# Twelve products of zeros ahead of the first projection, and newly drawn orders of loads, low parts and attention steps, in a hybrid attention layer on eight cores

## The chip, the cores and the metric

One Trainium2 chip, 8 cores. Every core runs the same program on its own 64 queries. The metric is the device time in microseconds (us) of the slowest core.

## The reference, cut to what matters

One layer with 512 tokens of width 1024, in float32. A pre-norm and one input projection feed three attention branches; their gated outputs go through one output projection and are added to the input.

```python
h = rms_norm(x, g_in)
(q_a, k_a, v_a, q_idx, k_idx, w_idx, z_a,
 c_q, c_kv, k_rope, z_b, q_m, z_m) = jnp.split(h @ w_in, offsets, axis=-1)
# A: 6 heads; an indexer picks 128 keys for each query, ALiBi, causal by chunks of 64
score = einsum('bqh,bqhk->bqk', w_idx, relu(einsum('bqhd,bkd->bqhk', q_idx, k_idx)))
_, idx = lax.top_k(where(admissible, score, -inf), 128)
# B: 6 heads of 96; q = rms_norm(c_q) @ w_uq, kv = rms_norm(c_kv) @ w_ukv, rotary part, mask by chunks
# M: 4 heads over 256 memory tokens; k, v = rms_norm(mem) @ w_mk, @ w_mv
y = concatenate([y_a * silu(z_a), y_b * silu(z_b), y_m * silu(z_m)], -1)
x = x + y @ w_out
```

## The kernel before, in words

Each core computes the keys and values of all 512 tokens, since its queries may see them, and the queries, gates and output of its own 64 tokens. There is no traffic between the cores.

A product in float32 is made of parts: each operand is split into a high part, a copy into the fp32r type, and a low part, the rest after subtraction. A projection with keys takes three products (high by high, high by low, low by high). For the own tokens `own` holds the high part in 64 columns and the low part in 64 others, so two products do. Small products that take plain float32 (transposes, folds, sums, scores) are issued as they are; each shows as two PE instructions where it is not a transpose.

The input weights come in 48 chunks, 8 for each of six rounds: 0 to 7 the key latent, 8 to 15 the keys of A with the indexer, 16 to 23 the queries and values of A, 24 to 31 the gates, 32 to 39 the memory, 40 to 47 the output. Chunk c is 128 rows of the round's weights. The step `weights.c` appears on several engines: SyncE issues its load, ScalarE copies the high part (`w_hi`), and VectorE or GpSimd subtracts for the low part (`w_lo`). PE's step `p.c.part` multiplies with chunk c; a chunk has one to three parts, each going to its own banks. Six raw buffers and four high buffers are used in turn, in the order of the loads. The load of the chunk at place n waits until PE is done with the chunk at place n-6, and ScalarE's copy until PE is done with the chunk at place n-4.

The whole kernel follows five orders written out by hand, one for each of SyncE's loads, GpSimd, ScalarE, VectorE and PE. An engine takes its steps strictly in this order, so a step that waits holds all behind it. Semaphores tie the engines together; the orders decide only who is served first. Any order in which no two engines wait for each other gives the same result.

Steps that matter below:
- `x.k` (high and low part of the normed input's k-th 128 rows), `sq.k` and `add.k` (its squares, added up for the norm), `x_sum.0` (their sum over rows on PE), `own.0` and `own_scale.0` (the own tokens), `own_sum.0` (their norm, from rows of x that are loaded for it), `inadm.0` (distances loaded, and the marks of keys that a query may not see).
- `evac_ckv`, `c_sum`, `b_kv.t`, `kn.t`, `vb.t`, `k_sums.t`, `k_scale.t`, `b_T.h`: the keys and values of B from the latent, tile by tile, their norms, and the transposes of head h into `kbT`. `k_scale.t` writes `k_nat`.
- `b_q`, `b_q_sum`, `b_q_squares`, `b_q_T`: the queries of B. VectorE's `b_q_sum.0` writes `q_n`, and `b_q_T` transposes it into `qbT`.
- `rel.j`, `score.0`, `topk.0` to `topk.15`, `distances.0`: the indexer's scores, 16 rounds of max and replace on VectorE, and the bias of branch A.
- `S.u`, `T.u`, `PV.u` for the units 0 to 2 (B), 3 to 5 (A), 6 and 7 (M): scores with softmax, transpose of the probabilities, product with the values. `S.0` on PE waits for the copy of `b_q_T` and of all `b_T`.
- `z_sum.n`, `scale_gates`, `y`, `y_split`: gates (SiLU), gated outputs and their split. `x_add` adds the input, `evac_out` writes the result.
- `mem.k`, `mem_sum.0`: the memory tokens, transposed for the product, and by rows for their norm.

Before its order PE runs three products of zeros, of 512, 512 and 128 columns (`WARM_UP`), which are of the same kind as the new ones. In the profile an engine's work on a tile stands at the line of the helper: L634 is every copy of ScalarE, L848 every low part of VectorE, L1121 every transpose, L1344 the scores of B.

## Time and profile before

| | us |
|---|---|
| median of 3 runs | 163.01 |
| lowest, highest | 161.73, 163.17 |
| profiled execution | 161.51 |
| its span (core 7, the slowest) | 159.7 |
| spans of the 8 cores | 154.9 to 159.7 |
| PE busy on core 7 | 143.5 |
| VectorE, ScalarE, GpSimd busy | 107.9, 107.5, 74.9 |

The profile is of one execution. Its span runs from the first to the last instruction of the slowest core, and its device time is 1.8 us longer. PE is the matmul engine, DVE is VectorE, ACT is ScalarE, POOL is GpSimd, SP is SyncE, which issues the loads. Times in the rows are in us from the start of the span unless they are said to be ns. PEclk is the granted clock of PE as a share of 2.4 GHz.

### The profile page before, as it was taken

What the parts mean: (1) busy time and instruction counts of PE and PEld (TensorE: products, weight loads), DVE (VectorE), ACT (ScalarE), POOL (GpSimd) and SP (SyncE); (2) the same over time, 40 slices, a digit from 0 to 9 for tenths busy, and PEclk for the clock granted to TensorE, in tenths of its full rate; (3) what the DMA queues carried; (4) which work ended last, traced back from release to release, by engine and by line L of the source; (5) the groups of instructions that cost most, each with busy time, mean ns of one, the idle gap of its engine ahead of it and who ended that gap; (6) DMA issues with size and microseconds to landing.
All of it is one profiled execution on the core that took longest, in us unless ns stands there. A gap on an engine that the chain in (4) does not pass through costs nothing.

```text
span 159.7 us, 2167 instructions; the slowest of 8 cores (154.9 to 159.7 us)
## 1 busy us (share of the span) xinstructions
PE 143.5 (90%) x670; PEld 114.8 (72%) x670; DVE 107.9 (68%) x206; ACT 107.5 (67%) x182; POOL 74.9 (47%) x68
## 2 busy tenths in 40 slices
...
GB/s 87 230 318 296 324 344 308 273 272 41 218 105 262 102 188 263 155 249 123 129 4 17 281 95 2 124 263 289 239 79 142 242 142 240 158 0 158 107 0 66
DMA packets 11101, 27.69 MB, mean 173 GB/s; under 512 B 2257, under 2 KB 3537, under 8 KB 10961
## 3 DMA queue, kind: packets, MB, share of 16 engines
...
q10 hardware_dynamic: 144, 0.11, 0.2%
...
## 4 chain that ended last, share of the span: by engine, by line
PE 67%; DMA 11%; DVE 9%; SPq 4%; ACT 3%; POOL 3%; issue 2%; DVEq 0%; ACTq 0%
DMA w_raw<-in_w 11%; PE bank L1151 10%; PE bank L1148 10%; PE bank L1149 10%; PE bank L1121 7%; PE bank L1141 7%; PE bank L1139 7%; PE bank L1344 2%; DVE score L998 2%; DVE top L997 2%; SPq L511 2%; PE bank L1311 1%; PE bank L1382 1%; ACT w_hi L634 1%; PE bank L1377 1%
## 5 line engine op out<-in xcount | busy, mean ns | idle before, releaser
L563 POOL TENSOR_TENSOR w_lo<-w_raw,w_hi 128x1024 fp32r<-128x1024 f32 (+2 forms) x17 | 36.7, 2165 | 44.6 <-ACT w_hi L634 44.5
L634 ACT ACTIVATE w_hi<-w_raw 128x1024 fp32r<-128x1024 f32 (+2 forms) x40 | 40.0, 1009 | 20.3 <-DMA w_raw<-in_w 10.1
L848 DVE TENSOR_TENSOR w_lo<-w_raw,w_hi 128x1024 fp32r<-128x1024 f32 (+2 forms) x23 | 28.4, 1241 | 10.8 <-ACT w_hi L634 10.8
L1148 PE MATMUL bank<-w_hi,hT_hi 128*128 128x480 f32 (+1 forms) x64 | 24.8, 387 | 0.0
L1149 PE MATMUL bank<-w_hi,hT_lo 128*128 128x480 f32 (+1 forms) x64 | 24.7, 386 | 0.0
L1151 PE MATMUL bank<-w_lo,hT_hi 128*128 128x480 f32 (+1 forms) x64 | 24.6, 385 | 0.0
L1139 PE MATMUL bank<-w_hi,own 128*128 128x512 f32 (+3 forms) x48 | 19.3, 404 | 1.2 <-ACT w_hi L634 1.2
L1141 PE MATMUL bank<-w_lo,own 128*128 128x512 f32 (+3 forms) x48 | 17.0, 368 | 0.6 <-DVE w_lo L848 0.6
L1151 PEld LDWEIGHTS bank<-w_lo,hT_hi 128*128 128x128 f32 x64 | 13.4, 209 | 1.1
L1148 PEld LDWEIGHTS bank<-w_hi,hT_hi 128*128 128x128 f32 x64 | 13.4, 209 | 1.0
L1149 PEld LDWEIGHTS bank<-w_hi,hT_lo 128*128 128x128 f32 x64 | 13.4, 209 | 1.0
L1139 PEld LDWEIGHTS bank<-w_hi,own 128*128 128x128 f32 x48 | 9.8, 204 | 3.6 <-issue 2.4
L1141 PEld LDWEIGHTS bank<-w_lo,own 128*128 128x128 f32 x48 | 9.6, 200 | 3.3 <-DVE w_lo L848 1.4
L997 DVE MAX8 top<-score 128x8 f32<-128x512 f32 x16 | 11.0, 689 | 0.2
L998 DVE MATCH_REPLACE8 score<-top,score 128x512 f32<-128x512 f32 x16 | 10.8, 676 | 0.0
L1158 PE MATMUL bank<-hT_hi,w_key_hi 128*128 128x512 f32 x8 | 4.1, 506 | 5.0 <-ACT hT_hi L634 4.9
L1121 PE MATMUL bank<-tab,k_nat 128*96 128x128 f32 x24 | 6.2, 421 | 2.5 <-DVE q_n L1014 2.2
L1148 PE MATMUL bank<-w_hi,mT_hi 128*128 128x512 f32 x16 | 7.3, 455 | 0.0
L1121 PEld LDWEIGHTS bank<-tab,k_nat 128*96 128x96 f32 x24 | 4.1, 196 | 3.9 <-DVE k_nat L952 2.7
L1139 PE MATMUL bank<-w_hi,yT 128*128 128x512 f32 x16 | 6.8, 422 | 0.0
L1072 DVE TENSOR_REDUCE row_max<-bank 128x1 f32<-128x512 f32 (+1 forms) x5 | 2.9, 583 | 5.4 <-PE bank L1344 4.2
L1151 PE MATMUL bank<-w_lo,mT_hi 128*128 128x512 f32 x16 | 6.4, 400 | 0.1
...
## 6 DMA issues: line engine op xcount, KB each, us to landing
w_raw<-in_w SPq DMA_DIRECT2D x24, 512.0 KB, 5.2
...
memT_raw<-in_memT SPq DMA_DIRECT2D x1, 1024.0 KB, 7.2
mem_nat<-in_mem SPq DMA_DIRECT2D x1, 1024.0 KB, 6.1
...
```

The source lines that it names most:

```text
L563: nc.gpsimd.tensor_tensor(lo_of(c), raw_of(c), hi_of(c).bitcast(F32), ALU.subtract).then_inc(lo_pool_ready, 1)
L634: return nc.scalar.activation(dst, src, func, **kw)
L848: return nc.vector.tensor_tensor(dst, src, hi.bitcast(F32), ALU.subtract)
L997: then(nc.vector.max(top8[:, :], score[:, :]))
L998: score_steps[0] = mark(nc.vector.match_replace(score[:, :], top8[:, :], score[:, :], MARK))
L1121: return nc.tensor.transpose(dst, src, ident[0:n, 0:n])
L1139: nc.tensor.matmul(bank, stationary, hi[:, cols], start=(k == 0), stop=False)
L1141: return closes(key, nc.tensor.matmul(bank, stationary, lo[:, cols], start=False, stop=(k == KC - 1)))
L1148: nc.tensor.matmul(bank, t_hi[:, k, tile(t)], hi[:, cols], start=(k == 0), stop=False)
L1149: nc.tensor.matmul(bank, t_lo[:, k, tile(t)], hi[:, cols], start=False, stop=False)
L1151: return closes(key, nc.tensor.matmul(bank, t_hi[:, k, tile(t)], lo[:, cols], start=False, stop=(k == KC - 1)))
L1158: nc.tensor.matmul(bank, hi[:, cols], hT_hi[:, k, :], start=(k == 0), stop=False)
```

## The change

Two things. PE's order begins with twelve steps `warm.0` to `warm.11`, each a product of zeros with 256 columns in plain float32 into bank 1, ahead of `p.0.0`. And all five orders are replaced by new ones with the same steps. The diff, cut to what is spoken of:

```diff
     LOADS: """
-        weights.6 own_sum.0 weights.5 weights.0 weights.1 weights.7 x.0 own.0 weights.3 x.1 weights.4 weights.8
-        weights.2 weights.9 weights.10 x.2 x.5 x.3 inadm.0 weights.11 x.7 x.4 x.6 weights.12 tab.0 weights.13
...
-        weights.22 weights.21 mem.0 weights.23 weights.24 weights.25 weights.26 weights.28 weights.27 weights.29
-        mem_sum.0 weights.30 weights.31 weights.34 weights.33 weights.32 x_own.0 weights.35 weights.36
+        weights.1 weights.6 weights.3 weights.8 weights.5 x.0 weights.0 x.3 x.1 weights.7 x.2 weights.4 own.0
+        inadm.0 x.4 x.6 x.5 weights.2 u_split.0 own_sum.0 x.7 weights.9 weights.10 tab.0 weights.11 weights.12
...
+        weights.22 mem.0 weights.21 weights.23 weights.24 weights.25 weights.26 mem_sum.0 weights.28 weights.27
+        weights.29 x_own.0 weights.30 weights.31 weights.34 weights.33 weights.32 weights.35 weights.36
     GPSIMD: """
-        clear.0 own_sum.0 weights.10 weights.14 x_sum.0 weights.16 c_sum.0 ka_sums.0 k_sums.0 weights.21
-        cq_sum.0 k_sums.1 weights.23 k_sums.2 weights.26 k_sums.3 weights.24 q_T.0 b_q_sum.0 weights.28
-        weights.29 q_sum.0 mem_sum.0 weights.32 weights.35 weights.37 distances.0 weights.38 weights.39
-        distances.1 distances.2 weights.40 weights.42 km_sums.0 weights.47
+        clear.0 own_sum.0 x_sum.0 weights.11 c_sum.0 k_sums.0 ka_sums.0 cq_sum.0 k_sums.1 k_sums.2 k_sums.3
+        weights.24 b_q_sum.0 mem_sum.0 weights.28 q_T.0 weights.30 weights.31 q_sum.0 weights.33 weights.37
+        distances.0 distances.1 distances.2 km_sums.0
     SCALAR: """
-        rel.2 rel.3 weights.23 kn.1 vb.1 weights.24 kn.2 vb.2 weights.26 kn.3 vb.3 mem.0 mem.1 mem.2 mem.3 b_q.0
-        weights.25 evac_q.0 b_q_sum.0 evac_q.1 weights.28 b_T.0 q_T.0 b_T.1 b_T.2 b_q_T.0 b_T.3 b_T.4 ka_T.0
-        b_T.5 evac_va.0 evac_va.1 evac_va.2 evac_va.3 ka_T.1 weights.27 weights.29 S.0 mem_sum.0 weights.30
-        weights.31 weights.34 weights.33 T.0 ka_T.2 weights.32 evac_z.0 evac_z.1 weights.35 S.1 weights.37
-        weights.36 z_sum.0 weights.38 weights.39 z_sum.1 S.2 weights.41 evac_mem.0 km_squares.0 T.1 weights.40
...
+        weights.22 kn.3 vb.3 mem.0 rel.2 mem.1 mem.2 mem.3 b_q.0 weights.21 rel.3 ka_T.0 weights.24 ka_T.1 b_T.0
+        weights.23 b_T.1 b_T.2 b_T.3 weights.26 b_T.4 ka_T.2 evac_q.0 b_T.5 evac_q.1 b_q_sum.0 evac_va.0
+        evac_va.1 weights.25 evac_va.2 mem_sum.0 q_T.0 weights.28 b_q_T.0 evac_va.3 weights.27 weights.29
+        weights.30 S.0 weights.31 weights.34 T.0 weights.33 weights.32 evac_z.0 evac_z.1 weights.35 z_sum.0 S.1
+        weights.37 weights.36 z_sum.1 weights.38 weights.39 S.2 weights.41 T.1 weights.40 S.3 S.4 evac_mem.0
     VECTOR: """
-        gains.0 weights.6 weights.5 weights.0 weights.1 weights.7 own_scale.0 x.0 weights.3 own.0 x.1 add.1
-        weights.4 weights.8 weights.2 weights.9 inadm.0 add.2 x.2 x.3 add.3 weights.11 x.4 add.4 add.5 x.5 x.6
...
-        k_sums.0 weights.20 ka_scale.0 rel.2 cq_sum.0 rel.3 k_sums.1 k_scale.0 weights.22 score.0 topk.0
-        k_sums.2 topk.1 k_scale.1 topk.2 k_sums.3 topk.3 k_scale.2 mem.0 topk.4 topk.5 k_scale.3 b_q_sum.0
-        weights.25 b_q_squares.0 topk.6 mem.1 mem.2 topk.7 topk.8 S.0 topk.9 weights.27 topk.10 q_sum.0 topk.11
+        gains.0 weights.1 weights.6 weights.3 weights.8 x.0 weights.5 weights.0 x.1 weights.7 add.1 x.2 x.3
+        weights.4 inadm.0 own_scale.0 add.2 x.4 own.0 add.3 x.5 weights.2 x.6 add.4 u_split.0 add.5 add.6 x.7
...
+        k_sums.3 mem.0 rel.2 k_scale.1 mem.1 k_scale.2 mem.2 mem.3 k_scale.3 rel.3 weights.21 score.0 topk.0
+        weights.23 topk.1 topk.2 weights.26 topk.3 b_q_sum.0 b_q_squares.0 topk.4 weights.25 topk.5 topk.6
+        topk.7 topk.8 weights.27 weights.29 S.0 q_sum.0 topk.9 topk.10 topk.11 weights.34 weights.32 topk.12 S.1
+        topk.13 weights.35 topk.14 topk.15 distances.0 weights.36 S.2 weights.39 weights.38 S.3 S.4 weights.41
     TENSOR: """
-        p.0.0 p.1.0 p.8.0 p.8.1 p.8.2 p.9.0 p.9.1 p.9.2 p.10.0 p.2.0 p.3.0 p.10.1 p.10.2 p.11.0 p.11.1 p.4.0
-        p.5.0 p.6.0 p.7.0 p.11.2 p.12.0 p.12.1 p.12.2 c_sum.0 x_sum.0 p.13.0 p.13.1 p.13.2 p.14.0 p.15.0 p.14.1
...
-        score.0 p.21.0 p.21.1 b_kv.2 p.21.2 p.22.0 b_kv.3 p.22.1 p.23.0 p.23.1 b_q.0 p.22.2 p.23.2 b_q_sum.0
-        b_T.0 q_T.0 b_T.1 b_T.2 b_q_T.0 b_T.3 b_T.4 ka_T.0 b_T.5 ka_T.1 S.0 p.24.0 p.24.1 p.25.0 p.25.1 q_sum.0
+        warm.0 warm.1 warm.2 warm.3 warm.4 warm.5 warm.6 warm.7 warm.8 warm.9 warm.10 warm.11 p.0.0 p.1.0 p.8.0
+        p.8.1 p.2.0 p.3.0 p.8.2 p.4.0 p.5.0 p.6.0 p.7.0 p.9.0 p.9.1 x_sum.0 p.9.2 p.10.0 c_sum.0 p.10.1 p.10.2
...
+        ka_T.1 b_T.0 score.0 b_T.1 p.21.0 b_T.2 p.21.1 b_T.3 p.21.2 b_T.4 ka_T.2 p.22.0 p.23.0 b_T.5 p.22.1
+        b_q_sum.0 p.23.1 p.22.2 p.23.2 b_q_T.0 q_T.0 p.24.0 p.25.0 p.26.0 S.0 p.24.1 p.25.1 p.26.1 q_sum.0
+        p.27.0 p.28.0 p.27.1 p.28.1 p.29.0 p.29.1 T.0 S.1 p.30.0 p.30.1 PV.0 p.31.0 p.31.1 p.32.0 z_sum.0 p.32.1
+        p.33.0 p.34.0 p.35.0 p.33.1 p.34.1 p.35.1 z_sum.1 S.2 p.36.0 p.36.1 p.37.0 p.37.1 S.3 T.1 S.4 p.38.0
...
                 if kind == "p":
                     project(*index)
+                if kind == "warm":
+                    nc.tensor.matmul(psum[1][:, 0:256], zeros[:, 0:P], zeros[:, 0:256], start=True, stop=True)
```

Of the low parts, `weights` 10, 14, 16, 21, 23, 26, 29, 32, 35, 38, 39, 40, 42 and 47 move from GpSimd's order to VectorE's, and 11, 30, 31 and 33 from VectorE's to GpSimd's.

## Rows read from the trace of the kernel before

**Rows 1.** Span and mean granted clock of a core.
```profile
core 5: 154.9 us, clock 0.930
core 7: 159.7 us, clock 0.880
```
**Rows 2.** The page's busy time: us, share of the span, instructions.
```profile
PE 143.5 (90%) x670; PEld 114.8 (72%) x670; DVE 107.9 (68%) x206; ACT 107.5 (67%) x182; POOL 74.9 (47%) x68
```
**Rows 3.** Timeline of PE, core 7, 0 to 24: start, us, instructions.
```profile
1.44 3.91 PE L1194 MATMUL bank<-zeros 128*128 128x512 f32 x6 [1.44 <-DVE zeros L879]
10.23 0.77 PE L1158 MATMUL bank<-hT_hi,w_key_hi 128*128 128x512 f32 x1 [4.88 <-ACT hT_hi L634]
...
16.18 0.79 PE L1141 MATMUL bank<-w_lo,own 128*128 128x512 f32 x1 [0.64 <-DVE w_lo L848]
```
**Rows 4.** Windows: stretch, length, busy us by engine, PEclk, DMA share, GB/s; cores 7, 7, 0.
```profile
8.00:10.00 2.00, 0.00 (x0) 0.00 (x0) 1.43 (x5) 2.00 (x8) 0.88 (x2) 0.58 1.08 298
...
21.00:22.00 1.00, 1.00 (x5) 0.80 (x3) 0.65 (x1) 0.86 (x2) 1.00 (x1) 0.52 0.98 324
...
19.00:20.00 1.00, 1.00 (x5) 0.85 (x4) 0.00 (x0) 1.00 (x3) 1.00 (x1) 0.63 1.00 346
```
**Rows 5.** Chain of waits, core 7: a product of 480, one of 512 columns.
```profile
18.21 0.40 PE bank L1151
...
106.39 0.24 PE bank L1141
```
**Rows 6.** Timeline of PE, core 7 (two rows) and core 5.
```profile
86.89 1.18 PE L1291 MATMUL bank<-q_nat,tab 128*128 128x288 f32 x4
90.30 1.06 PE L1121 MATMUL bank<-tab,k_nat 128*96 128x128 f32 x4 [2.22 <-DVE q_n L1014]
...
88.69 0.61 PE L1121 MATMUL bank<-tab,k_nat 128*96 128x128 f32 x4 [2.20 <-DVE q_n L1014]
```
**Rows 7.** Score products of B: ns min/median/max, first and last start; cores 5, 7.
```profile
L1344 PE MATMUL bank<-kbT,qbT x12: 590/592/667, 96.3 to 118.7; 97*128 97x512 f32 x12
...
L1344 PE MATMUL bank<-kbT,qbT x12: 590/592/786, 100.9 to 123.7; 97*128 97x512 f32 x12
```
**Rows 8.** Timeline of ScalarE, core 7: high part of the first big weights.
```profile
13.38 1.25 ACT L634 ACTIVATE w_hi<-w_raw 128x1256 fp32r<-128x1256 f32 x1 [0.85 <-DMA w_raw<-in_w]
```
**Rows 9.** Timeline of VectorE, core 7: `own`'s low part and `inadm`.
```profile
10.99 0.69 DVE L848 TENSOR_TENSOR own<-own_raw,own 128x512 fp32r<-128x512 f32 x1
...
21.36 1.08 DVE L987 TENSOR_SCALAR inadm<-ndist 128x512 f32<-128x512 f32 x1 [2.25 <-DMA ndist<-in_ndist]
```
**Rows 10.** Loads on the page: count, KB each, median us to landing.
```profile
w_raw<-in_w SPq DMA_DIRECT2D x24, 512.0 KB, 5.2
...
memT_raw<-in_memT SPq DMA_DIRECT2D x1, 1024.0 KB, 7.2
mem_nat<-in_mem SPq DMA_DIRECT2D x1, 1024.0 KB, 6.1
```
**Rows 11.** Timeline of ScalarE, core 7, 90 to 122.
```profile
90.92 1.06 ACT L634 ACTIVATE w_hi<-w_raw 128x1024 fp32r<-128x1024 f32 x1 [2.03 <-DMA w_raw<-in_w]
...
93.48 0.88 ACT L634 ACTIVATE qamT<-bank 64x320 f32<-64x320 f32 x2 [1.02 <-PE bank L1311]
...
96.46 0.55 ACT L634 ACTIVATE qbT<-bank 96x192 f32<-96x192 f32 x2 [0.27 <-PE bank L1121]
...
106.86 1.05 ACT L634 ACTIVATE mem_nat<-mem_nat 128x1024 f32<-128x1024 f32 x1
...
121.08 1.28 ACT L634 ACT_TABLE_LOAD   x1
```
**Rows 12.** Groups on the page: busy us, mean ns of one, idle before.
```profile
L563 POOL TENSOR_TENSOR w_lo<-w_raw,w_hi 128x1024 fp32r<-128x1024 f32 (+2 forms) x17 | 36.7, 2165 | 44.6 <-ACT w_hi L634 44.5
...
L848 DVE TENSOR_TENSOR w_lo<-w_raw,w_hi 128x1024 fp32r<-128x1024 f32 (+2 forms) x23 | 28.4, 1241 | 10.8 <-ACT w_hi L634 10.8
...
L997 DVE MAX8 top<-score 128x8 f32<-128x512 f32 x16 | 11.0, 689 | 0.2
```

More of the change, by code:

```diff
@@ L95 @@
+        weights.24 b_q_sum.0 mem_sum.0 weights.28 q_T.0 weights.30 weights.31 q_sum.0 weights.33 weights.37
+        distances.0 distances.1 distances.2 km_sums.0
     """,
     SCALAR: """
-        weights.6 own_sum.0 weights.5 weights.0 weights.1 weights.7 sq.0 x.0 weights.3 own.0 x.1 weights.4 sq.1
-        weights.8 weights.2 weights.9 weights.10 x.2 sq.2 x.3 sq.3 weights.11 x.4 sq.4 sq.5 x.5 x.6 x.7
-        weights.12 sq.6 sq.7 evac_ckv.0 weights.13 weights.14 weights.15 weights.16 weights.18 evac_q_idx.0
@@ L105 @@
[L105 to L108 removed]
+        weights.1 weights.6 weights.3 weights.8 weights.5 sq.0 x.0 weights.0 x.1 weights.7 sq.1 x.2 x.3
@@ new lines @@
+        weights.4 sq.2 sq.3 x.4 own.0 sq.4 x.5 weights.2 x.6 sq.5 u_split.0 sq.6 own_sum.0 x.7 sq.7 weights.9
+        evac_ckv.0 weights.10 weights.11 weights.12 weights.13 weights.14 vb.0 kn.0 weights.15 weights.16 kn.1
+        vb.1 u_split.1 weights.18 evac_q_idx.0 evac_wc.0 evac_ka.0 evac_ka.1 sq_ka.0 wc_T.0 q_idx_T.0 sq_ka.1
+        weights.17 evac_ka.2 evac_ka.3 sq_ka.2 sq_ka.3 kn.2 vb.2 weights.19 kidx_T.0 weights.20 rel.0 rel.1
+        weights.22 kn.3 vb.3 mem.0 rel.2 mem.1 mem.2 mem.3 b_q.0 weights.21 rel.3 ka_T.0 weights.24 ka_T.1 b_T.0
@@ L109 @@
+        weights.44 S.6 weights.47 T.6 y_split.1 S.7 weights.45 T.7 weights.46 y_split.2 evac_high.0 evac_high.1
+        evac_high.2
     """,
     VECTOR: """
[L111 to L114 removed]
@@ L115 @@
-        k_sums.0 weights.20 ka_scale.0 rel.2 cq_sum.0 rel.3 k_sums.1 k_scale.0 weights.22 score.0 topk.0
-        k_sums.2 topk.1 k_scale.1 topk.2 k_sums.3 topk.3 k_scale.2 mem.0 topk.4 topk.5 k_scale.3 b_q_sum.0
-        weights.25 b_q_squares.0 topk.6 mem.1 mem.2 topk.7 topk.8 S.0 topk.9 weights.27 topk.10 q_sum.0 topk.11
-        mem.3 weights.30 weights.34 weights.33 weights.31 topk.12 S.1 topk.13 topk.14 topk.15 distances.0
-        weights.36 S.2 weights.41 S.3 scale_gates.0 y.0 S.4 km_sums.0 weights.43 y_split.0 S.5 km_scale.0
@@ L120 @@
-        scale_gates.1 weights.44 S.6 y.1 S.7 y_split.1 scale_gates.2 weights.45 y.2 weights.46 y_split.2
-        evac_out.0 evac_out.1 evac_out.2
+        gains.0 weights.1 weights.6 weights.3 weights.8 x.0 weights.5 weights.0 x.1 weights.7 add.1 x.2 x.3
+        weights.4 inadm.0 own_scale.0 add.2 x.4 own.0 add.3 x.5 weights.2 x.6 add.4 u_split.0 add.5 add.6 x.7
+        add.7 weights.9 evac_ckv.0 weights.10 x_sum.0 c_sum.0 weights.12 weights.13 weights.14 k_sums.0
+        weights.15 weights.16 k_sums.1 u_split.1 weights.18 wc_T.0 q_idx_T.0 weights.17 kidx_twice.0 kr_rotate.0
@@ new lines @@
+        ka_sums.0 weights.19 kidx_T.0 cq_sum.0 k_scale.0 k_sums.2 weights.20 rel.0 rel.1 ka_scale.0 weights.22
+        k_sums.3 mem.0 rel.2 k_scale.1 mem.1 k_scale.2 mem.2 mem.3 k_scale.3 rel.3 weights.21 score.0 topk.0
+        weights.23 topk.1 topk.2 weights.26 topk.3 b_q_sum.0 b_q_squares.0 topk.4 weights.25 topk.5 topk.6
+        topk.7 topk.8 weights.27 weights.29 S.0 q_sum.0 topk.9 topk.10 topk.11 weights.34 weights.32 topk.12 S.1
+        topk.13 weights.35 topk.14 topk.15 distances.0 weights.36 S.2 weights.39 weights.38 S.3 S.4 weights.41
```

25 lines of the change are left out of this document (11 added, 14 removed).

## The prediction

> **What bounds the kernel now.** First read the spans of the cores, since the time is that of the slowest: core 7 runs 159.7 us, core 5 runs the same program in 154.9 [rows 1]. Then the page's busy times: PE is busy 90% of core 7's span [rows 2]. So nearly all of the span is PE work, and only three things can move it: time in which PE idles, time in which its clock is low, and work added to it. The reader should look for these, in order of time.
>
> The timeline of PE begins with the three warm-up products (six instructions, 1152 columns in 3.91 us), then PE idles until the first real product at 10.23, and has steady work only from 16.18 [rows 3]. The granted clock falls to half between 8 and 10 us and comes back between 21 and 22 on core 7, between 19 and 20 on core 0 [rows 4]. In the chain of waits a product of 480 columns then costs 0.40 us, which is 1.2 GHz, and one of 512 columns costs 0.24 us later, at 2.4 GHz [rows 5].
>
> The second loss is at 88. After `b_q_sum.0` PE waits 2.22 us on core 7 for VectorE's `q_n`, as `b_q_sum.0` is queued on VectorE behind `topk.5` and `k_scale.3`; core 5 has the same wait (2.20) [rows 6]. Core 7's clock falls there to 1.2 GHz, core 5's does not. From the end of this wait to the first score product of branch B core 7 takes 10.6 us (90.30 to 100.9), core 5 takes 7.6 (88.69 to 96.3) [rows 6, 7]; from there to the end they take 58.8 and 58.6. So the low clock costs core 7 3.2 us, and the wait 2.2.
>
> **The start.** The twelve products have 12 x 256 = 3072 columns of the same kind as the warm-up's. By its 3.91 us for 1152 [rows 3] they take 10.4 us at 1.2 GHz and 5.2 at 2.4, and so end at 15.8 or at 10.5. At the fast end they lie wholly in the idle time before 10.23 and cost nothing; at the slow end the six products of `p.0.0` and `p.1.0`, some 2.6 us, run until 18.4, 1.2 us past the moment that I find next.
>
> That moment is `p.8.0`, which now comes after two key products and needs the low part of `own`. The bytes ahead of and with `own` are 2356 KB in the new order of loads. The first big weights had the same 2356 KB in the old one and landed at 13.38 [rows 8]. VectorE now does `inadm.0` before `own_scale.0`, so it also waits for the 256 KB of distances: at about 300 GB/s [rows 4] 0.9 us, to 14.2. Then come 1.08 for `inadm` [rows 9] and three steps of `own` (scaling on VectorE, copy on ScalarE, subtraction on VectorE) at about 0.69 each [rows 9]: `p.8.0` starts at some 17.3, against steady work from 16.18 and one product done before it. That is 1.5 us later. PE has then idled for some 4 us, as the two key products need about the time from 10.2 to 13 for their data, as now. In the trace the clock of core 7 fell between 8 and 10, so at the latest 4.7 us behind the end of the warm-up at 5.35 [rows 3, 4]. So I take it that the clock falls again before 17.3: the products are spent before the wait that matters. At half clock until as long after as in core 7 the start costs +1.5; with core 0's earlier return (2.7 us of steady work at half less, so 1.4) it costs +0.1. I take **+0.8**. If the clock holds, 5.8 us at half become 2.9 and the start gives -1.4, of which 0.4 goes to `p.9.0`. Its weights have 5224 KB ahead and with them, 2868 KB more than landed by 13.38; at the 324 GB/s of [rows 4] they are there at 22.5, and the copy (1.25) and a subtraction of as much or more follow, to some 25.3. So the low end is -1.0.
>
> The Trainium skill, page "TensorE: Matmul & The Clock Gate", section "Why this matters for your kernels", advises keeping TensorE busy and avoiding idle gaps between bursts of matmuls. By its rule of a warm-up the half clock at the start would be gone; the trace's own fall after the first warm-up says that what counts is whether work follows. The first makes the sum 1.8 lower, the second is my sum.
>
> **The wait at 88.** The new order puts all four `k_scale` ahead of `topk.0`, and `b_q_sum.0` on VectorE after `topk.3`, with twelve pieces of projection and the transposes on PE beside it. From the score to `q_n` VectorE has four `topk` (0.69 twice each), two low parts of 1.2 and `b_q_sum` (about 1.9), so some 10 us [rows 12]; PE has some 12 us of work before it asks for `q_n` (27 products of three chunks' shares at 0.18 or more, six groups of four transposes at 0.61 or less, the 1.18 of `b_q_sum`, and 18 products more). The wait goes: **-2.2**, and with it the low clock over thin transposes: **-3.2**.
>
> **What is late next.** `S.0` needs `b_q_T`'s copy on ScalarE. Ahead of that copy ScalarE now has `mem_sum.0`, `q_T.0` and `weights.28`. SyncE issues the memory rows when `b_T.5` is done, and `weights.28` only after `p.22.2`. Let zero be the end of `p.22.2`. `p.22.1`, `b_q_sum`, `p.23.1` and `p.22.2` take about 4.5 us of PE (three times six products of 384 columns, 0.18 each by the 0.24 of 512 [rows 5], and 1.18 [rows 6]); the memory rows, 6.1 us to land [rows 10], are there at 1.6. `mem_sum` is two pieces of 1.05 [rows 11], to 3.7; `q_T` 0.88, to 4.6; `weights.28` lands at 5.2 by the median [rows 10], its copy takes 1.06, to 6.3; `b_q_T` 0.55, to 6.8 [rows 11]. That ScalarE does stand waiting for this very load shows in the trace: 2.03 us of idle before it [rows 11]. PE meanwhile has `p.23.2` (1.1), `b_q_T` and `q_T` (0.6 and 1.2, from 0.61 for four transposes [rows 6] and twice the 0.55 us of ScalarE at least), and `p.24.0` to `p.26.0` (six of 0.24): 4.3 in all. `S.0` waits **+2.5**. If the load lands in 4 us it is 1.9, and if in 7.2, as the transposed memory did [rows 10], it is 4.5; with no load in the way it is nothing. Queued behind the waiting `S.0` on PE are `p.24.1` to `p.26.1`, and behind their end the loads of 30, 31 and 34. A pause like this lowered core 7's clock but not core 5's. Dense work follows here: the clock returned after 3 us of it on core 0 and 5.8 on core 7, so a fall costs 1.5 to 2.9, no fall nothing. I take **+1.0**.
>
> **The rest.** Fourteen low parts go from GpSimd to VectorE and four the other way, a net ten more at 1.24 us mean for VectorE against 2.2 for GpSimd [rows 12]. VectorE's new stretch from the score to the distances has about 36 us of work: 16 `topk` of 1.4, seven low parts of up to 1.2, and about 5 for the rest; PE has some 40 beside it by my count of its products, waits and all. I cost it at nothing; were that cover gone, each us of VectorE would be one of `S.3`'s. GpSimd takes `weights.30` and `weights.31`, each about 1 us longer than VectorE, and ScalarE copies `weights.30` ahead of `S.0`'s exponential, for which `T.0` waits. Bounds: 0 (PE behind anyhow) and 1.5; a gain is excluded, since both engines only get later. ScalarE also gets `S.1` between `z_sum.0` and `z_sum.1`, which splits SiLU and Exp: two more table loads of 1.28 [rows 11], 2.6 us on an engine that is 67% busy, and ahead of `S.2`. They lie beside `p.36` and `p.37`. I take **+0.4** for all of it. The Trainium skill, "ScalarE: Activation LUTs", section "Rules for kernel authors", says to finish one table set before switching. This speaks against the new order; with its 2.7 us a switch the two would be 5.4 of ScalarE, and the sum perhaps 2 us higher. The trace shows the loads at 1.28 with no gap behind.
>
> Sum: 0.8 - 2.2 - 3.2 + 2.5 + 1.0 + 0.4 = -0.7. The profiled run took 161.51 (span 159.7, 1.8 around it), so 160.8; the median of the three runs, 163.01, is 1.5 above the profiled one: **162.3 us**.
>
> **The rivals.** (1) *The warmed clock holds to `p.8.0`.* Against it speaks the fall at 8 to 10, for it that core 7 flipped late and that PE's pause is a little shorter. The start gives -1.0 instead of +0.8: 160.5. (2) *`S.0` does not wait*, as the memory rows and `weights.28` land early or PE is behind. Without 2.5 and 1.0: 158.8; with (1) also, 157.0. (3) *Slower: the wait at `S.0` takes the place of the one at 88 and is longer.* The landing of 7.2 makes it 4.5 (+2.0), and the clock falls for as long as it does now (3.2 instead of 1.0, +2.2): 166.5. It decides for slower by 1% once the wait and its clock together cost over 5.8 us instead of 3.5. For it: ScalarE's 2.03 us of idle before this load. (4) *The change doesn't do what it says*: `k_scale.3` still comes late, since four roots of GpSimd are in a row before it, and PE waits there as now, with the start unchanged: 163.0.
>
> **How the numbers follow.** Forecast 0.34, (1) 0.20, (2) 0.17, (3) 0.18, (4) 0.11. A measurement here can tell about 1%: below 161.4 is faster, above 164.6 slower. The forecast's own spread of 1 us puts a fifth of it below 161.4 and a tenth above: faster 0.07 + 0.20 + 0.16 = 0.43, same 0.24 + 0.09 = 0.33, slower 0.24. The likeliest case alone is 161 to 163.6; signs are mixed, so the range goes from (1) with (2) to (3): 157.0 to 166.5.
>
> **What would show it.** In the profile after: the warm products at 0.85 or 0.43 us each and their end; the clock before the first L1139, and its start near 17.3; no wait of `b_T` on `q_n` or `k_nat`; an idle of PE before the first L1344 of about 2.5, with ScalarE's `w_hi` waiting for a DMA ahead of the copy to `qbT`; the clock after it; four table loads instead of two. I am wrong if the clock holds at the start or if loads land in 2 us rather than 5.

## The result and the profile after

The changed kernel is slower. Over five runs of each, side by side, it took 166.89 us (166.12 to 167.47) against 161.73 (160.40 to 163.17) before: ratio 1.034, 95% interval 1.027 to 1.041. A second comparison on another chip gave 1.037 (1.026 to 1.048). The ratios and intervals, here and below, leave out executions in which the cores of one die ran at a lower clock and over 1% longer than the others. The forecast was 162.3 us with a range of 157.0 to 166.5, so the time lies just outside it and the move has the other sign. The profiled execution took 166.12 us, of which the span is 163.2 on core 1, the slowest; that answers to the 161.51 and 159.7 before. So of the 4.6 us between the two, 3.5 lie in the spans and 1.1 outside them (2.9 us against 1.8).

First the spans, against [rows 1]:

```profile
core 1: 163.2 us, clock 0.930
...
core 7: 158.2 us, clock 0.942
```

The fastest core has lost 3.3 us against before, the slowest 3.5. The page's busy times, against [rows 2]:

```profile
PE 144.5 (89%) x694; PEld 115.1 (71%) x694; DVE 119.8 (73%) x216; ACT 109.2 (67%) x184; POOL 54.5 (33%) x58
```

PE has 24 instructions more, the twelve warm products. VectorE took 11.9 us of work over and GpSimd lost 20.4. Now the timeline of PE on core 1 up to the first products of `own`, against [rows 3] (start, us, what ran, and in brackets the idle time before it and who ended it):

```profile
1.44 3.92 PE L1196 MATMUL bank<-zeros 128*128 128x512 f32 x6 [1.44 <-DVE zeros L881]
5.20 5.35 PE L1202 MATMUL bank<-zeros 128*128 128x256 f32 x24
11.63 0.50 PE L1160 MATMUL bank<-hT_hi,w_key_hi 128*128 128x512 f32 x1 [1.09 <-ACT w_key_hi L636]
...
13.65 0.40 PE L1164 MATMUL bank<-hT_lo,w_key_hi 128*128 128x512 f32 x1
18.55 0.80 PE L1141 MATMUL bank<-w_hi,own 128*128 128x512 f32 x1 [4.50 <-DVE own L850]
```

The warm products end at 10.55, at 0.45 us a step of two instructions, which is 2.4 GHz. They do warm the two key products, whose instructions start 0.23 us apart from 12.96 on. Then nothing comes for 4.5 us. The windows of the same core (length, busy us of PE, its weight loads, VectorE, ScalarE, GpSimd, then PEclk, DMA share, GB/s) show what is left of the warmth, against [rows 4]:

```profile
16.00:18.00 2.00, 0.00 (x0) 0.00 (x0) 2.00 (x4) 1.31 (x3) 0.00 (x0) 1.00 1.04 328
18.00:20.00 2.00, 1.46 (x4) 1.26 (x5) 2.00 (x5) 2.00 (x5) 0.00 (x0) 0.64 1.00 351
20.00:22.00 2.00, 2.00 (x6) 1.66 (x6) 2.00 (x3) 1.31 (x3) 0.00 (x0) 0.50 0.96 289
22.00:24.00 2.00, 2.00 (x10) 1.67 (x9) 1.75 (x4) 2.00 (x4) 0.76 (x2) 1.00 1.00 314
```

The wait of [rows 6] on `q_n` is gone. In its place stands this, in PE's timeline and in ScalarE's, core 1, against [rows 7, 11]:

```profile
98.11 0.39 PE L1143 MATMUL bank<-w_lo,own 128*128 128x512 f32 x1
102.13 3.75 PE L1348 MATMUL bank<-kbT,qbT 97*128 97x512 f32 x4 [3.63 <-ACT qbT L636]
...
113.57 0.65 PE L1123 MATMUL bank<-tab,prob 128*128 128x128 f32 x4 [1.25 <-ACT prob L816]
```
```profile
96.21 1.06 ACT L636 ACTIVATE mem_nat<-mem_nat 128x1024 f32<-128x1024 f32 x1 [0.60 <-DMA mem_nat<-in_mem]
...
98.31 0.86 ACT L636 ACTIVATE qamT<-bank 64x320 f32<-64x320 f32 x2
100.30 1.06 ACT L636 ACTIVATE w_hi<-w_raw 128x1024 fp32r<-128x1024 f32 x1 [1.13 <-DMA w_raw<-in_w]
101.38 0.55 ACT L636 ACTIVATE qbT<-bank 96x192 f32<-96x192 f32 x2
...
111.70 1.06 ACT L636 ACTIVATE w_hi<-w_raw 128x1024 fp32r<-128x1024 f32 x1 [2.59 <-DMA w_raw<-in_w]
112.67 0.76 ACT L816 ACTIVATE prob<-bank,neg_max,q_scale 128x512 f32<-128x512 f32 x1
...
120.12 1.28 ACT L636 ACT_TABLE_LOAD   x1
...
122.03 1.28 ACT L816 ACT_TABLE_LOAD   x1
```

`qbT`'s copy is ready to run and stands behind `weights.28`, whose load ScalarE awaits for 1.13 us, as the prediction had it; 3.75 us for four instructions is 1.2 GHz. At 111.70 the same happens again: the exponential of `S.0` stands behind the copy of `weights.30`, which waits 2.59 us for its load, and `T.0` waits 1.25.

To account for the time, I take every core's windows between fixed points of the work and the median over the eight cores (us).

| kernel | idle to first `own` | idle from there to 80 | idle 80 to `S.0` | idle `S.0` to `S.3` | idle behind | PE busy | span |
|---|---|---|---|---|---|---|---|
| before | 7.3 | 0.7 | 3.0 | 0.2 | 5.3 | 141.9 | 158.4 |
| the change | 7.1 | 0.1 | 3.6 | 2.1 | 4.8 | 143.7 | 160.7 |
| the change again | 6.9 | 0.9 | 3.9 | 1.8 | 5.0 | 140.7 | 160.2 |

Between the two slowest cores (7 before, 1 after) the sum is: warm products +5.2, idle +2.5, all other PE work -4.2 since less of it runs at half clock, together +3.5, the difference of the spans. So the change did buy back half clock. The products of zeros themselves fill time in which PE would have idled; what is paid is the first product of `own`, at 18.55 instead of 14.77, and the waits behind it. `S.3` starts at 128.6 in the median core, against 126.9.

The rows of this table come from two chips. From the first `own` to 80 the median PEclk is 0.89 before and 0.91 after on the first chip, and 0.96 in the repeat on the second. In the executions timed beside the repeat the median core of the kernel before has a span of 155.5 us, not 158.4, and that of the change 160.7. So there the change loses some 5 us in the median core, and not the 2 that the table's last column shows.

### The profile page after: what moved, and what is told of

Its sections match the earlier page's. It is cut to its first block, busy times and chain, and to the rows that moved or that the text cites. A ratio compares the mean times of both kernels' runs of the same rounds, so it can differ in the third digit from the quotient of the medians.

```text
span 163.2 us, 2217 instructions; the slowest of 8 cores (158.2 to 163.2 us)
## 1 busy us (share of the span) xinstructions
PE 144.5 (89%) x694; PEld 115.1 (71%) x694; DVE 119.8 (73%) x216; ACT 109.2 (67%) x184; POOL 54.5 (33%) x58
## 4 chain that ended last, share of the span: by engine, by line
PE 67%; DVE 14%; DMA 8%; ACT 4%; issue 3%; SPq 2%; DVEq 0%; ACTq 0%
PE bank L1150 10%; PE bank L1153 10%; PE bank L1151 10%; PE bank L1141 6%; PE bank L1143 5%; PE bank L1123 5%; DMA xT_raw<-in_xT 4%; DVE w_lo L850 4%; DMA w_raw<-in_w 4%; PE bank L1348 3%; PE bank L1381 3%; DVE score L1000 2%; DVE top L999 2%; DVE hT_lo L853 2%; ACT w_hi L636 2%
## 5 line engine op out<-in xcount | busy, mean ns | idle before, releaser
L850 DVE TENSOR_TENSOR w_lo<-w_raw,w_hi 128x1024 fp32r<-128x1024 f32 (+2 forms) x33 | 42.1, 1292 | 13.0 <-ACT w_hi L636 12.8
L1151 PE MATMUL bank<-w_hi,hT_lo 128*128 128x480 f32 (+1 forms) x64 | 24.0, 376 | 0.0
L1153 PE MATMUL bank<-w_lo,hT_hi 128*128 128x480 f32 (+1 forms) x64 | 23.9, 373 | 0.0
L565 POOL TENSOR_TENSOR w_lo<-w_raw,w_hi 128x1024 fp32r<-128x1024 f32 (+2 forms) x7 | 15.8, 2267 | 15.4 <-ACT w_hi L636 15.4
L1143 PE MATMUL bank<-w_lo,own 128*128 128x512 f32 (+3 forms) x48 | 17.5, 377 | 0.2
L1153 PEld LDWEIGHTS bank<-w_lo,hT_hi 128*128 128x128 f32 x64 | 12.9, 202 | 1.0
L1348 PE MATMUL bank<-kbT,qbT 97*128 97x512 f32 x12 | 7.5, 760 | 3.6 <-ACT qbT L636 3.6
L542 POOL TENSOR_SCALAR ssx<-ssx 128x1 f32<-128x1 f32 (+1 forms) x2 | 0.6, 288 | 27.9 <-ACT x_rows L636 20.2
L586 POOL TENSOR_SCALAR kss<-kss,krss 128x6 f32<-128x6 f32 x4 | 2.6, 638 | 20.3 <-DVE krot L869 20.3
L1348 PEld LDWEIGHTS bank<-kbT,qbT 97*128 97x128 f32 x12 | 2.6, 234 | 6.5 <-ACT qbT L636 4.0
```

The source lines that it names most:

```text
L565: nc.gpsimd.tensor_tensor(lo_of(c), raw_of(c), hi_of(c).bitcast(F32), ALU.subtract).then_inc(lo_pool_ready, 1)
L850: return nc.vector.tensor_tensor(dst, src, hi.bitcast(F32), ALU.subtract)
L1143: return closes(key, nc.tensor.matmul(bank, stationary, lo[:, cols], start=False, stop=(k == KC - 1)))
L1151: nc.tensor.matmul(bank, t_lo[:, k, tile(t)], hi[:, cols], start=False, stop=False)
L1153: return closes(key, nc.tensor.matmul(bank, t_hi[:, k, tile(t)], lo[:, cols], start=False, stop=(k == KC - 1)))
L1348: ins = nc.tensor.matmul(bank[:, :], qbT[0:BD + 1, h, :], kbT[0:BD + 1, h, :], start=(n == 0), stop=(n == 1))
```

## The experiments

Eighteen kernels, one of them the change again, each against the kernel before on the same chip. The steps moved are written as in the five orders. The first four:

**No warm products.**
```diff
-        warm.0 warm.1 ... warm.11 p.0.0 p.1.0 p.8.0
+        p.0.0 p.1.0 p.8.0
```


> The changed kernel without the twelve products. Theory 1 (three waits of PE in the new orders, for the own tokens at 14 us, for the copy of b_q_T at 98 us and for the exponential at 112 us, cost more than the removed wait at 88 gave): the clock falls in the wait for the own tokens whether or not PE was warmed, so the time stays within 1 us of the changed kernel's 166.9. Theory 2 (the twelve products themselves cost, by delaying the first projection or by the clock that they spend): 1.5 to 3 us faster than the changed kernel, and the first key product starts before 11 us instead of at 11.6.

**The warm products alone**, in the kernel before.
```diff
-        p.0.0 p.1.0 p.8.0
+        warm.0 warm.1 ... warm.11 p.0.0 p.1.0 p.8.0
```


> The kernel before with the twelve products and nothing else. They end at 10.6 us, where the first key product starts at 10.2 to 10.5 on most cores. Theory 1: harmless; if the clock holds over the 1 to 3 us of waits for the first big chunk, the half clock from 16 to 22 us is gone and the kernel is 1 to 2.5 us faster than before, else the same. Theory 2: 1 us or more slower than before.

**The start as before**, with `b_kv.0` and `b_kv.1` back to back.
```diff
+        (all queues up to p.12.2 in the old order) c_sum.0 x_sum.0 b_kv.0 b_kv.1 p.13.0
```


> The changed kernel with the orders of before up to chunk 12 on all engines (u_split.0 moved up, the low part of chunk 10 back on GpSimd and that of 11 back on VectorE), the twelve products kept. Theory 1: PE's steady work begins at 16 instead of 18.6 us, the start costs 2 to 3 us, so 164 us. Theory 3 (VectorE's ten more low parts are what costs, all over the kernel): within 1 us of the changed kernel.

**`b_q_T` first on ScalarE.**
```diff
-        evac_va.2 mem_sum.0 q_T.0 weights.28 b_q_T.0 evac_va.3
+        evac_va.2 b_q_T.0 q_T.0 mem_sum.0 weights.28 evac_va.3
```


> The changed kernel with one edit on ScalarE: the copies of b_q_T and q_T ahead of mem_sum and of the high part of chunk 28. Theory 1: the 3.6 us of idle before the first score product of B go, and the low clock after it (four score products in 3.75 us instead of 1.9, six gate products at half), so 4 to 6 us faster than the changed kernel: 161 to 163 us. Theory 3: under 1 us. If the wait only moves to the next load or exponential: 2 to 3 us faster.

| run | ratio | 95% interval |
|---|---|---|
| no warm products | 1.044 | 1.034 to 1.054 |
| warm products alone | 1.003 | 0.999 to 1.008 |
| start as before | 1.068 | 1.058 to 1.078 |
| `b_q_T` first | 1.033 | 1.022 to 1.042 |

The warm products are nearly neutral wherever they are, and no interval here tells their effect from nothing. The start as before is no evidence on the start: my own edit made PE wait 5.5 us for `kn`. With `b_q_T` first the wait of 3.6 us is gone and the time hardly moves. The timeline of PE on its core 7 says why, two new waits a little behind:

```profile
101.78 0.50 PE L1141 MATMUL bank<-w_hi,own 128*128 128x512 f32 x1 [1.33 <-ACT va L636]
...
104.95 1.28 PE L1321 MATMUL bank<-tab,qam_sq 128*128 128x1 f32 x10 [1.51 <-POOL qam_sq L546]
```

The next four: the change as it is; the kernel before with its own gap partly closed; `own` early in the change, with and without the warm products.

> The changed kernel itself, as the mark for the other three of this chip: 3 to 4% slower than before, with waits of about 4.5, 3.5 and 1.2 us in front of the first product with own tokens, the first score product of B and T.0.

```diff
-        p.22.2 p.23.2 b_q_sum.0        (TENSOR)
+        p.22.2 b_q_sum.0 p.23.2
-        topk.4 topk.5 k_scale.3 b_q_sum.0   (VECTOR)
+        topk.4 k_scale.3 b_q_sum.0 topk.5
```


> The kernel before with four moves and nothing of the change: on PE b_q_sum.0 ahead of p.23.2, on ScalarE b_q_sum.0 right behind b_q.0, on VectorE k_scale.3 and b_q_sum.0 ahead of topk.5. Theory 1: PE's wait on q_n at 88 us (2.2 us, up to 3.3 in another run) shrinks below 1 us and the clock holds there on more cores: 2 to 5 us faster than before. Rival (the wait at 88 only covers work of VectorE that comes due at S.3 anyway): within 1 us of before.

```diff
-        x.0 weights.0 x.3 x.1 weights.7 x.2 weights.4 own.0     (LOADS)
+        x.0 weights.0 own.0 x.1 weights.7 x.3 x.2 weights.4
-        weights.0 x.1 ... weights.4 inadm.0 own_scale.0 add.2 x.4 own.0   (VECTOR)
+        weights.0 own_scale.0 x.1 own.0 ... weights.4 inadm.0 add.2 x.4
```


> The changed kernel with the own tokens early: own's load right behind weights.0's, own_scale and own ahead of inadm and of x.1 to x.4 on VectorE, own behind x.1 on ScalarE. Theory 1: the idle of 4.5 us before p.8.0 shrinks to 1 or 2 us, the clock that the twelve products raised holds, steady work begins at 14 to 15 us at 2.4 GHz, and 3 to 5 us of the changed kernel's time go, if the next weights (chunk 9, at 23 to 25 us) don't hold PE up; with that wait 1 to 2 us. Theory 3 (VectorE's added low parts): under 1 us.

> The same without the twelve products. Theory 1: PE then runs its first 5 or 6 us of steady work at 1.2 GHz, but it has work in hand only up to the arrival of chunk 9, so the products are worth 0 to 2.5 us here: if e6 waits for chunk 9, the two are equal. Theory 2 (the products cost): e7 faster than e6.

| run | ratio | 95% interval |
|---|---|---|
| the change again | 1.037 | 1.026 to 1.048 |
| gap closed, in before | 0.994 | 0.988 to 0.999 |
| `own` early | 1.036 | 1.026 to 1.045 |
| the same, no warm products | 1.029 | 1.013 to 1.045 |

`own` early brings the first own product from 18.9 to 14.8 and gives nothing: PE then waits some 2.6 us, on most cores, for the high part of a key weight, which had stood behind `own`'s wait. The repeat of the change is the most telling run of all, by two of its cores. Core 2 has a span of 157.9 us, core 3 of 163.9. PE, core 2, then core 3, and ScalarE on core 3:

```profile
99.71 1.95 PE L1348 MATMUL bank<-kbT,qbT 97*128 97x512 f32 x4 [1.80 <-ACT qbT L636]
```
```profile
102.72 2.05 PE L1348 MATMUL bank<-kbT,qbT 97*128 97x512 f32 x2 [4.17 <-ACT qbT L636]
```
```profile
100.89 1.06 ACT L636 ACTIVATE w_hi<-w_raw 128x1024 fp32r<-128x1024 f32 x1 [2.09 <-DMA w_raw<-in_w]
```

On core 2 the copy of `weights.28` starts at 97.88 with no wait. Windows of core 2, then of core 3, PEclk as the third number from the end:

```profile
104.00:108.00 4.00, 3.25 (x13) 2.09 (x12) 3.93 (x8) 2.30 (x5) 0.63 (x1) 1.00 0.82 309
```
```profile
104.00:108.00 4.00, 4.00 (x8) 2.06 (x8) 0.00 (x0) 0.28 (x1) 1.59 (x2) 0.50 0.05 18
```

A load 2.1 us late makes a wait 2.4 us longer, and behind the wait of 4.17 the clock is at half, behind that of 1.80 it is not: from `S.0` to `S.3` PE is busy 27.8 us on core 3 and 24.9 on core 2. So 2.1 us of lateness come with 5.3 here, most of the 6.0 between the cores, and the slowest core is the one with the latest load. But the length of the wait alone does not say whether the clock falls. Core 7 of the same execution waited 1.80 us as well and stood at half clock from a microsecond later, for some 3 us (busy 26.2 us), while core 0 waited 2.57 and kept the full clock. In the first profile of the change the clock fell on all eight cores, behind waits of 1.79 to 3.63.

The repeat also has a wait that the first profile lacks, of 1.45 to 1.47 us on all eight cores. PE, VectorE and GpSimd on core 3:

```profile
83.54 0.45 PE L1143 MATMUL bank<-w_lo,own 128*128 128x384 f32 x1 [1.46 <-DVE w_lo L850]
```
```profile
80.10 3.39 DVE L850 TENSOR_TENSOR w_lo<-w_raw,w_hi 128x1024 fp32r<-128x1024 f32 x1
```
```profile
79.73 2.67 POOL L565 TENSOR_TENSOR w_lo<-w_raw,w_hi 128x1024 fp32r<-128x1024 f32 x1 [1.07 <-ACT w_hi L636]
```

This is the low part of chunk 21, one of the fourteen that moved to VectorE. It starts 0.37 us behind GpSimd's low part of chunk 24 and takes 3.39 us instead of 1.22. In the first profile (core 1) VectorE starts first, by 0.11 us: its low part takes 1.22, GpSimd's 3.34, and PE does not wait. The wait of 1.45 to 1.48 stands in the other kernels made from the change as well.

Then both waits at once, the start by itself in both directions, and the old gap closed for good.

```diff
+        own early as above, and b_q_T first as above
```


> The change with both of its long waits of PE removed at once: own's three steps as early as before (and its load), and b_q_T's and q_T's copies ahead of the memory sum on ScalarE. Theory I (the two waits, 4.5 to 4.8 and 3.6 to 4.2 us, are the loss): some 4 to 6 us less than the change, ratio 1.00. Theory II (the time is given back at other waits, as with each of them alone, since work between S.0 and S.3 starts no earlier): ratio 1.025 to 1.035, the first score product of branch B near 98 but S.3 still near 128.

```diff
-        p.12.2 c_sum.0 x_sum.0 b_kv.0 b_kv.1 p.13.0 ... p.14.1
+        p.12.2 p.13.0 c_sum.0 x_sum.0 p.13.1 p.13.2 b_kv.0 p.14.0 p.14.1 b_kv.1
```


> The change, with the start of the kernel before put back up to p.12.2 (loads, low parts, copies), the sums and the first keys of branch B then taken one product group apart so that PE does not wait for the copies. Theory I (the new start costs the time): ratio 1.00 to 1.01, S.3 near 126. Theory II (what comes after S.0 in the new order costs it, however it starts): ratio 1.02 to 1.035, S.3 at 128 or later.

```diff
+        (all queues of the change up to p.12.2, without b_kv.0) p.13.0 (from here the kernel before)
```


> The converse: the kernel before with the change's start up to p.12.2, without the warm products. Theory I: the start brings its loss along, ratio 1.015 to 1.03. Theory II: the old order behind it has slack to take it up, ratio 1.00 to 1.01.

This last kernel did hold the twelve warm products, against what its expectation says.

```diff
-        b_kv.3 p.22.1 p.23.0 p.23.1 b_q.0 p.22.2 p.23.2 b_q_sum.0      (TENSOR)
+        b_kv.3 b_q.0 p.22.1 p.23.0 p.23.1 b_q_sum.0 p.22.2 p.23.2
-        k_scale.2 mem.0 topk.4 topk.5 k_scale.3 b_q_sum.0              (VECTOR)
+        k_scale.2 k_scale.3 b_q_sum.0 mem.0 topk.4 topk.5
-        weights.26 k_sums.3                                            (GPSIMD)
+        k_sums.3 weights.26
```


> The kernel before with the wait at 88 closed for good: b_q earlier on PE and ScalarE, k_scale.3 and b_q_sum straight behind k_scale.2 on VectorE, and GpSimd's weights.26 behind the last k_sums. Theory I (a wait removed there is worth its length): the wait of 2.2 to 3.3 us gone, ratio 0.975 to 0.985. Theory II (given back at later waits): ratio 0.995 to 1.005, with longer waits for probT or S.3's operands.

| run | ratio | 95% interval |
|---|---|---|
| both waits away | 1.022 | 1.016 to 1.029 |
| start as before, repaired | 1.030 | 1.007 to 1.053 |
| the change's start in before | one execution, 160.94 us against 159.09 | |
| gap closed more | 0.990 | 0.964 to 1.016 |

The two waits gave 0.5% and 0.1% when each was removed alone; together they give 1.5% against the repeat. The chips differ, and of these only the four waits below lie clear of the repeat's interval. The median core is 3.6 us behind the kernel before in the same runs, and has gained at the start and at `S.0` what it loses in between (table below). The change's start on the old rest costs 1.9 us, in one execution against two. The repaired start on the new rest is no better than the change itself, with waits for low parts (3.9 us in all on core 7, where 1.5 are those of chunk 21), `wc` (1.8) and `kn` (1.4). Closing the old gap fully was inconclusive; a wait of 2.1 was left.

For the remaining four waits and the low parts:

```diff
-        q_T.0 weights.30 weights.31 q_sum.0 weights.33 weights.37       (GPSIMD)
+        q_T.0 weights.29 q_sum.0 weights.32 weights.35 weights.37 ... weights.38 weights.39 ... 40 42 ... 47
```


> The change with the low parts of chunks 29 and up shared out between VectorE and GpSimd as in the kernel before; everything else as in the change. Theory A (the ten more low parts on VectorE cost time between S.0 and S.3): PE's idle there falls from about 2 us to under 1, ratio 1.02. Theory B (they lie beside other work; it is the queue of ScalarE that costs): ratio 1.03 to 1.04, as the change.

```diff
+        (all queues of the change up to q_T.0) S.0 p.24.0 p.24.1 (from here the kernel before)
```


> The change up to q_T.0, with its wait at S.0, and every queue from S.0 on in the order of the kernel before. Theory A (the new order behind S.0 costs 1.5 us or more of its own): idle between S.0 and S.3 under 1 us, ratio 1.02 to 1.025. Theory B (all the loss is made by S.0's wait, its clock and the start): ratio 1.03 to 1.04.

```diff
-        evac_va.2 b_q_T.0 q_T.0 mem_sum.0 weights.28 evac_va.3          (SCALAR, of both waits away)
+        evac_va.2 evac_va.3 b_q_T.0 q_T.0 mem_sum.0 weights.28
-        mem_sum.0 weights.28 q_T.0                                      (GPSIMD)
+        q_T.0 mem_sum.0 weights.28
```


> Both long waits removed as in the run with both, and the two that came up in their place too: the last copy of va ahead of b_q_T's on ScalarE (PE waited 1.3 us for it), and GpSimd's squares for q_sum ahead of the memory sum (1.5 us). Theory A (each wait that goes is worth its length): ratio 1.005 to 1.01. Theory B (the rest is given back at T.0 and the probabilities, since ScalarE and the loads are late there anyhow): ratio 1.02, with waits for probT and prob over 5 us.

```diff
+        gap closed as in the 0.994 above, and warm.0 ... warm.11 ahead of p.0.0
```


> The kernel before with b_q_sum earlier (0.994 alone) and the twelve warm products (1.003 alone). Theory A (the warm products only fill an idle time): 0.99 to 1.00, no better than without them. Theory B (the warmed clock adds to it once the later wait is shorter): 0.98 to 0.99.

| run | ratio | 95% interval |
|---|---|---|
| low parts as before | 1.078 | 1.071 to 1.085 |
| before's order from `S.0` on | 1.050 | 1.044 to 1.056 |
| four waits away | 1.013 | 1.004 to 1.021 |
| gap closed and warm products, in before | 0.986 | 0.980 to 0.992 |

Giving the low parts back makes it 4% worse, so these are not the loss. The earlier ones that moved (chunks 10, 14, 16, 21, 23 and 26) were not given back in any run. PE's idle behind `S.3` grows to 9.1 us in the median core. The timeline of VectorE, then of GpSimd, core 4, shows two ways in which it does:

```profile
134.69 1.02 DVE L1075 SCALAR_TENSOR_TENSOR neg_max<-row_max,q_scale 128x1 f32<-128x1 f32 x1
...
136.36 2.37 DVE L1075 SCALAR_TENSOR_TENSOR neg_max<-row_max,q_scale 128x1 f32<-128x1 f32 x1
...
142.79 0.16 DVE L1075 SCALAR_TENSOR_TENSOR neg_max<-row_max,q_scale 128x1 f32<-128x1 f32 x1
...
150.30 0.76 DVE L1057 TENSOR_TENSOR kvm<-kvm,km_root 128x256 f32<-128x256 f32 x2 [4.58 <-POOL km_root L542]
```
```profile
136.32 2.39 POOL L564 TENSOR_TENSOR w_lo<-w_raw,w_hi 128x1024 fp32r<-128x1024 f32 x1 [0.62 <-ACT w_hi L635]
...
145.87 2.36 POOL L564 TENSOR_TENSOR w_lo<-w_raw,w_hi 128x1024 fp32r<-128x1024 f32 x1 [7.16 <-ACT w_hi L635]
...
148.61 1.67 POOL L542 TENSOR_TENSOR km_root<-km_ss,half 128x8 f32<-128x8 f32 x1
```

A step of the softmax, 0.16 us by itself, takes as long as the low part beside it, and the root of the memory keys stands behind another low part on GpSimd, with `kvm` on VectorE and 3.2 us of PE behind it.

The old order behind `S.0` on the new one ahead of it is slower too, but this run does not separate the two. Its edit takes `p.24.0` to `p.26.0` from ahead of `S.0`, some 2 us of work that had covered the wait, and `S.0`'s wait grew to 5.4 us on its slowest core. Only removing waits where they stand helped. The medians over the cores, as above:

| kernel | idle to first `own` | idle from there to 80 | idle 80 to `S.0` | idle `S.0` to `S.3` | idle behind | PE busy | span |
|---|---|---|---|---|---|---|---|
| warm products alone, in before | 3.5 | 0.9 | 3.9 | 1.1 | 4.9 | 142.1 | 155.9 |
| both waits away | 2.4 | 4.2 | 1.2 | 3.8 | 5.2 | 140.9 | 158.0 |
| four waits away | 2.7 | 4.1 | 1.3 | 2.5 | 4.8 | 141.1 | 157.2 |
| change's start in before | 7.1 | 0.2 | 3.7 | 0.7 | 4.9 | 141.0 | 157.7 |
| gap closed, warm | 3.5 | 0.9 | 3.5 | 0.8 | 5.0 | 140.3 | 153.9 |

The first row is as fast as the kernel before (1.003) and has the clock of these chips, so the others are best held against it. From both waits away to four the idle between `S.0` and `S.3` falls by 1.3 us. What stays is in part at the start: 4.1 us of idle behind `own`, where the first row has 0.9. The rest is waits for low parts of VectorE on all eight cores, that of chunk 21 and one of 1.5 to 1.8 us at 102 to 105, for a low part that stands behind `topk.8` in its queue. PE at the start, core 0:

```profile
16.56 0.38 PE L1153 MATMUL bank<-w_lo,hT_hi 128*128 128x480 f32 x1
19.60 0.50 PE L1160 MATMUL bank<-hT_hi,w_key_hi 128*128 128x512 f32 x1 [2.66 <-ACT w_key_hi L636]
...
20.86 0.63 PE L1164 MATMUL bank<-hT_lo,w_key_hi 128*128 128x512 f32 x1
```

The last two test the start, and the wait that the closed gap still has:

```diff
-        x.3 x.2 weights.4 inadm.0 x.4 x.6 x.5 weights.2                 (LOADS, of four waits away)
+        x.3 weights.2 x.2 weights.4 inadm.0 x.4 x.6 x.5
```


> The change with its four waits removed (1.013), and key weights 2 loaded and split ahead of chunk 4 rather than behind x.5: p.2.0 waited 2.7 us for their high part. Theory A (the rest of the loss is this wait, which stood behind own's): ratio 0.995 to 1.005. Theory B (given back later): 1.01 to 1.015, with PE waiting as long for x's later chunks.

```diff
-        k_sums.3 weights.24 q_T.0 b_q_sum.0                             (GPSIMD, of gap closed, warm)
+        k_sums.3 q_T.0 b_q_sum.0 weights.24
```


> The kernel before with b_q_sum earlier and the warm products (0.986), and GpSimd's weights.24 behind b_q_sum.0 on GpSimd, so that VectorE's last k_nat product does not start beside a low part of GpSimd. It took 2.65 us there instead of 0.55, on all eight cores 1.6 or more. Theory A (GpSimd's low part holds the product up, and PE's wait of 2.9 us for it): the product takes 0.55 us, the wait falls to about 0.8, ratio 0.97 to 0.98. Theory B (the 2.65 us have another cause, or the time is given back later): the wait stays at 2.9 or others grow, ratio 0.985 to 0.99.

| run | ratio | 95% interval |
|---|---|---|
| key weights 2 early | 1.037 | 1.027 to 1.046 |
| `weights.24` behind `b_q_sum.0` | 1.001 | 0.996 to 1.007 |

Key weights 2 early is as slow as the change: the wait becomes one of 2.3 us for a later chunk of `x`, followed by half clock, as loads share one queue and what goes ahead pushes something back. Of the other run, the timelines of VectorE and GpSimd on core 5 with the gap closed and the warm products, then VectorE on core 7 with `weights.24` moved:

```profile
84.73 2.65 DVE L951 TENSOR_TENSOR k_nat<-kn,kroot 128x384 f32<-128x384 f32 x1
```
```profile
84.61 2.35 POOL L564 TENSOR_TENSOR w_lo<-w_raw,w_hi 128x1024 fp32r<-128x1024 f32 x1
```
```profile
83.95 0.55 DVE L951 TENSOR_TENSOR k_nat<-kn,kroot 128x384 f32<-128x384 f32 x1
```

Its first theory was right on the cause: a VectorE product that starts just behind a low part of GpSimd ends 0.4 us behind it, 2.65 us instead of 0.55. PE's wait for `q_n` fell from 1.6 to 2.9 us, by core, to 0.5 to 0.8. It was wrong on the worth: the low part that moved back is late itself (PE, core 2, and the same wait on five others),

```profile
102.95 0.50 PE L1142 MATMUL bank<-w_lo,own 128*128 128x512 f32 x1 [2.46 <-DVE w_lo L849]
```

and the 1.4% are gone. Both cuts that looked free were given back.

## Why the prediction was wrong

The terms are held here against the profiled pair, core 7 before and core 1 after, whose spans differ by 3.5 us.

**What bounds the kernel: right.** PE was busy 89% of the span after, and the loss is found in its idle time and its clock.

**The start, +0.8: right in outcome, too small, some +1.4.** The warm products took the fast price and ended at 10.55, and the products behind `own` ran at 1.2 GHz until about 22. The clock fell later than forecast: it reads 1.00 up to 18.5, while PE waits, and 0.57 in the half microsecond in which `own`'s first product begins. The first key product came at 11.63 and not at 10.23, since ScalarE waits 2.12 us for the load of `weights.8` and copies its high part (1.25 us) ahead of the chunk and the key weight. `p.8.0` came at 18.55 and not at 17.3: the scaling of `own` began at 15.93 and not at 15.3, and VectorE did two other steps before the low part, which began at 17.80, 0.5 us behind ScalarE's copy. The half clock ends at 22.0 on both cores, so 2.4 us less of work at half clock and one product before it are lost, some 1.4 us. The same start in the old order cost 1.9, in one execution against two. The Trainium skill's page "TensorE: Matmul & The Clock Gate", section "Why this matters for your kernels", asks for steady work without gaps; the trace agrees, as behind the gap of 4.5 us the products ran at 1.2 GHz. With the warm products alone in the old order PE waited 1.0 to 2.2 us for the first big chunk, the clock still read 0.50 to 0.63 from 18 to 20 on all eight cores, and the time was 1.003 (0.999 to 1.008).

**The wait at 88, -2.2, and its clock, -3.2: both went, some -5.7.** No `b_T` waits for `q_n`. The mean PEclk from 80 to `S.0` is 0.96 in the median core, against 0.73 before. The -5.7 is what the other terms leave of the 3.5. In the repeat the wait for chunk 21's low part, 1.5 us, takes part of this back. The prediction had put the moved low parts at nothing.

**The new wait of `S.0`, +2.5, and its clock, +1.0: this is the step that failed, with +6.1 instead of +3.5.** The place, the queue and the load in it were as predicted. From the end of `p.22.2` at 94.0 the memory rows landed 2.2 us later (forecast 1.6), `weights.28` 6.3 (5.2), and `qbT` was copied at 7.9 (6.8), while PE asked for it at 4.5 (4.3). So `S.0` waited 3.6 us, and 4.2 on the slowest core of the repeat. Then the clock stood at half until 107.4: PE is busy 27.4 us from `S.0` to `S.3`, against 24.9 in the same order at full clock, so it cost 2.5 where the prediction took 1.0, between no fall and 1.5 to 2.9. In the repeat it was 4.2 and 2.9. Both are above the 5.8 that the prediction named as the point from which rival 3 decides. The sizes were those of a median load and of a clock that may hold, while the time is that of the slowest of eight cores. That rival 3's 166.5 us lies close to the measured 166.9 is in part luck: it starts from 163.0 before, which was 161.7 in the runs side by side, and its own step of +3.5 stands against +5.2.

**The rest, +0.4: mis-sized, some +1.7.** The idle between `S.0` and `S.3` grew by 2.1 us, by `T.0`'s wait of 1.25 behind the copy of `weights.30`, which the prediction had bounded at 1.5 and taken near nothing, and by two waits of 0.4 to 0.5 for low parts at 122 and 124. Behind `S.3` came 0.2 more, and 0.6 of low clock that the old order had there (27.5 busy for 26.9) went. The two added table loads were there at 1.28 us each.

These terms come to 3.5 instead of -0.7. The 1.1 us outside the spans had no term in the sum, which took 1.8 around the span as fixed.

**The other rivals.** Rival 1 (the clock holds to `p.8.0`) failed by little, at 18.5. Rival 2 (`S.0` does not wait) fell in the trace, and would have given little: made true by force, it is 1.033. Here the prediction's arithmetic was wrong as well: it counted waits as if one could go without the next one showing. The wait of 3.6 us hid 1.3 for `va` and 1.5 for the squares; `own`'s hid 2.6 for the key weights. Rival 4 did not occur.

What stays open: of four waits away, 1.3% are left, and I have only argued that they are the loads' order at the start and the two waits for VectorE's low parts; the run meant to show the first moved the wait instead, and none moved the low part of chunk 21. Why the start as before does not help on the new rest was not separated from the waits that this edit made. Nor do the runs show why the clock falls behind a wait of 1.80 us on one core and holds on another.
